# Merge, output projection and expert queries in two parts, the second between the rows of the expert lookup

**Trace summary.** One profiled execution on the slowest core, in us unless ns is written; L12 is line 12 of the kernel. 1 busy time (PEld: TensorE's weight loads), 2 busy tenths in 40 slices (PEclk: granted clock), 3 DMA queues, 4 the chain that ended last, 5 costly groups with the idle time before them and its releaser, 6 DMA issues.

```text
span 2380.2 us, 20989 instructions
## 1 busy us (share of the span) xinstructions
PE 1281.7 (54%) x6770; PEld 733.1 (31%) x6770; DVE 1184.6 (50%) x2777; ACT 247.8 (10%) x586; POOL 1099.2 (46%) x1226
## 2 busy tenths in 40 slices
PE   7997887889999967830543003551005540015523
PEld 5875545678886634410110000110001110001100
DVE  2104424401101467788823998707998419990051
ACT  2213323500000111110000000000000000000000
POOL 0005500000000054237777776777776777767774
PEclk9998897999999987975787555776557785558867
DMA  6215521073221286669999999999999999999997
GB/s 199 72 63 138 167 96 68 17 212 80 57 63 29 86 321 224 242 239 372 409 409 409 410 409 401 400 410 410 410 410 387 398 409 410 409 404 403 409 409 292
DMA packets 278580, 664.34 MB, mean 279 GB/s; under 512 B 36215, under 2 KB 128280, under 8 KB 278463
## 3 DMA queue, kind: packets, MB, share of 16 engines
q0 software_dynamic: 161792, 579.94, 62.1%
q1 hardware_dynamic: 116679, 83.06, 11.9%
HBM read 658.77 MB, written 4.18 MB: 279 GB/s over the span
## 4 chain that ended last, share of the span: by engine, by line
DMA 33%; PE 31%; POOL 14%; issue 8%; DVE 8%; SPq 4%; ACT 1%; DVEq 1%; POOLq 0%; ACTq 0%
PE bank L601 23%; DMA arena<-in_peer_v_dram,arena 17%; POOL arena L568 14%; DMA arena<-in_peer_u_dram,arena 14%; PE bank L1127 5%; DVE arena L1829 5%; PE bank L597 2%; SPq L463 1%; SPq L467 1%; SPq L464 1%; DVEq L1761 1%; PE bank L943 1%; DMA arena<-in_w_peer_q_dram 1%; DMA arena<-in_cache_mem_v_dram 0%; ACT arena L1154 0%
## 5 line engine op out<-in xcount | busy, mean ns | idle before, releaser
L568 POOL DMA_INDIRECT arena<-in_peer_u_dram,arena x544 | 510.8, 939 | 805.9 <-DVE arena L1810 633.5
L601 PE MATMUL bank<-arena 128*128 128x272 f32 (+10 forms) x2780 | 689.6, 407 | 57.9 <-DMA arena<-in_w_peer_q_dram 27.4
L1829 DVE CUSTOM_DVE_ANT_0 arena<-arena,bank 128x1024 f32<-128x1024 f32 x544 | 656.9, 1220 | 67.2 <-DMA arena<-in_peer_u_dram,arena 48.5
L568 POOL DMA_INDIRECT arena<-in_peer_v_dram,arena x544 | 514.6, 946 | 208.0 <-issue 133.3
L1127 PE MATMUL bank<-arena 128*32 128x512 f32 x2176 | 378.0, 828 | 372.8 <-DMA arena<-in_peer_v_dram,arena 372.8
L601 PEld LDWEIGHTS bank<-arena 128*128 128x128 f32 (+2 forms) x2780 | 491.7, 192 | 239.6 <-issue 116.7
L597 PE MATMUL bank<-arena 128*128 128x128 f32 (+5 forms) x774 | 121.1, 302 | 633.1 <-DVE arena L1845 546.9
L597 PEld LDWEIGHTS bank<-arena 128*128 128x128 f32 (+5 forms) x774 | 100.8, 156 | 668.2 <-DVE arena L1845 498.9
L1127 PEld LDWEIGHTS bank<-arena 128*32 128x32 f32 x2176 | 82.7, 132 | 664.4 <-issue 664.4
L1857 DVE TENSOR_TENSOR arena<-arena,bank 128x1024 f32<-128x1024 f32 x5 | 6.1, 1221 | 428.7 <-PE bank L1127 428.7
L1154 ACT ACTIVATE arena<-bank 128x512 f32<-128x512 f32 (+13 forms) x285 | 123.9, 453 | 378.6 <-PE bank L601 238.5
(11 more groups left out here) (151 smaller groups left out, 762.8 us busy)
## 6 DMA issues: line engine op xcount, KB each, us to landing
arena<-in_w_peer_q_dram SPq DMA_DIRECT2D x32, 512.0 KB, 8.9
arena<-in_w_in_dram SPq DMA_DIRECT2D x24, 512.0 KB, 5.9
arena<-in_peer_u_dram,arena POOLq DMA_INDIRECT x544, 13.5
arena<-in_peer_v_dram,arena POOLq DMA_INDIRECT x544, 10.5
arena<-in_cache_kv_latent_dram POOLq DMA_DIRECT2D x64, 128.0 KB
arena<-in_cache_kv_latent_dram SPq DMA_DIRECT2D x64, 128.0 KB, 2.1
arena<-in_w_in_dram SPq DMA_DIRECT2D x6, 1024.0 KB, 6.8
arena<-in_cache_mem_k_dram SPq DMA_DIRECT2D x8, 512.0 KB, 3.8
```

The lines of the kernel that those rows point to most:

```text
L568: pool.indirect_dma_start(out=ring[s % RING], out_offset=None, in_=table[0], in_offset=IndirectOffsetOnAxis(ap=ix, axis=0)).then_inc(land[ ...
L601: last = pe.matmul(dst, lhs(k), rhs(k), start=(k == 0), stop=(k == n - 1))
L1829: dve.tensor_tensor_reduce(ring[s % RING], ring[s % RING], h_dot, 1.0, 0.0, ALU.mult, ALU.add, act_a[:, p % 2, k:k + 1]).then_inc(u_free, 1)
```

**Old kernel.**

| | before |
|---|---|
| time, median of 3 runs | 2384.7 us (2383.54 to 2384.91) |
| profiled execution: its time / span of the trace | 2381.93 us / 2380.2 us |
| TensorE matmul busy | 1281.7 us (54%) |
| VectorE busy | 1184.6 us (50%) |
| GpSimd busy | 1099.2 us (46%) |
| ScalarE busy | 247.8 us (10%) |
| moved by DMA | 664.34 MB, mean 279 GB/s |
| largest shares of the chain of waits | DMA 33%, TensorE 31%, GpSimd 14% |

**Reference program.**

```python
def merge_branches(pool_y, mla_o, mem_o, gates, lp):
    g = sigmoid(gates).reshape(B, T, 3, 1024)          # gates = xn @ w_in[:, 1696:]
    merged = (g[:, :, 0] * (pool_y @ lp['w_pool_out']) + g[:, :, 1] * (mla_o @ lp['w_mla_out'])
              + g[:, :, 2] * (mem_o @ lp['w_x_out']))
    return merged @ lp['w_o']

def peer_ffn(h, lp):                                   # h is rmsnorm(x + merged @ w_o)
    q = einsum('nd,dhc->nhc', h, lp['w_peer_q'])       # 8 heads x 256
    s1, s2 = q[..., :128] @ peer_k1.T, q[..., 128:] @ peer_k2.T
    v1, i1 = top_k(s1, 16); v2, i2 = top_k(s2, 16)
    cand, cidx = all pairs v1 + v2, i1 * 128 + i2
    sc, sel = top_k(cand, 16)
    idx, gate = cidx[sel], softmax(sc)                 # 8 x 16 = 128 experts a token
    a = gelu(einsum('cd,ckd->ck', h, peer_u[idx]))     # 128 rows of 4 KB a token
    return einsum('ck,ckd->cd', gate * a, peer_v[idx]) # 128 more
y = h_before_norm + peer_ffn(...)                      # then the final rmsnorm
```

**Patch.**

`PARTS` splits the tokens into 256 (prompt tiles 1 and 2) and 288 (prompt tiles 3 and 4 and the sample tile). Merge, output projection, norm, transposes, queries and scores are one generator `part(g)` on each of TensorE, ScalarE and VectorE. Part 0 runs through; part 1 is advanced by a `Background` object, unit by unit, at set rows of the lookup: the merge's 48 half units at `u` rows 64 to 124 of the first tile and after each quad of its `v` rows, output projection, norms, transposes and queries at `u` rows of the second tile. Gate, branch, output and query weights are loaded once for each part (the query weights were already loaded twice). The merge's weights lie in four buffers of one branch and block instead of two of three branches, `w_o` in three buffers of 256 columns instead of one of all 1024, the query weights in six instead of three. The ring has 12 buffers instead of 14. VectorE picks a quarter ahead of the products in the first tile, and in later tiles the picks are cut into pieces, with background units between them. The transposes of ids and weights go to the banks of the sums.

```diff
-RING = 14
+RING = 12
+PARTS = ((0, 256, (0, 1)), (256, 288, (2, 3, 4)))
+MERGE = 3 * DK
+LAG = 4
+def background_ticks():
+    u0, v0, u1 = PLACE["u", 0, 0], PLACE["v", 0, 0], PLACE["u", 1, 0]
+    ticks = [u0 + 64 + 4 * h for h in range(16)]
+    ticks += [v0 + 4 * i + 3 for i in range(QUADS)]
+    ticks += [u1 + 4 + 3 * r for r in range(12)]
+    ticks += [u1 + 42 + 2 * t for t in range(3)]
+    ticks += [u1 + 50 + 3 * t for t in range(3)]
+    ticks += [u1 + 62 + 7 * j // 2 for j in range(QJ + 2)]
+    return ticks
+class Background:
+    def advance(self, tick):
+        while self.done < len(TICKS) and TICKS[self.done] <= tick:
+            next(self.units)
+            self.done += 1
...
 SyncE
-            def load_merge(f):
-                if f >= 2:
-                    sp.wait_ge(mg_mm, 3 * (f - 1))
...
+            def load_merge(g, n):
+                f, i = n // 3, n % 3
+                if n >= 4:
+                    sp.wait_ge(mg_mm, MERGE * g + n - 3)
+                elif g == 0:
+                    sp.wait_ge(mo_mm, NB)
+                else:
+                    sp.wait_ge(pq_mm, (12, 13, 15, 16)[n])
...
+            def load_wo(g, q):
+                if q < 3:
+                    sp.wait_ge(mg_mm, MERGE * g + 22 + q)
+                else:
+                    sp.wait_ge(wo_mm, 8 * g + len(PARTS[g][2]))
...
+            def load_queries(g, j):
+                if j < 6:
+                    sp.wait_ge(wo_mm, 8 * g + (j // 2 + 2) * len(PARTS[g][2]))
+                else:
+                    sp.wait_ge(pq_mm, QJ * g + j - 5)
...
 GpSimd
-                    pool.wait_ge(wo_ev, 2 * TILES)
                     pool.memset(zw[:], 0.0).then_inc(z_zero, 1)
...
 TensorE
+            def part(g):
+                c0, w, tiles = PARTS[g]
+                mine = slice(c0, c0 + w)
...
+                for n in range(MERGE):
+                    done, b = MERGE * g + n, 4 + 2 * (n % 2)
+                    src = (pyT, moT, xoT)[n % 3]
+                    pe.wait_ge(ld_mg[n % 4], mg0[n % 4] + 32 * (MERGE // 4 * g + n // 4 + 1))
+                    if done >= 2:
+                        pe.wait_ge(mg_ev, done - 1)
+                    sum_k(bank[:, b, 0:w], lambda k: wmg[:, n % 4, k], lambda k: xnT[:, k, mine], DK).then_inc(mg_gate, 1)
+                    yield
+                    sum_k(bank[:, b + 1, 0:w], lambda k: wmg[:, n % 4, 8 + k], lambda k: src[:, k, mine],
+                          4).then_inc(mg_mm, 1)
+                    yield
+                pe.wait_ge(mg_ev, MERGE * (g + 1))
+                for q in range(4):
+                    pe.wait_ge(ld_wo[q % 3], wo0 + 16 * wo_loads(g, q))
+                    for t, p in enumerate(tiles):
+                        r, n = 8 * g + q * len(tiles) + t, rows((p + 1) % TILES)
...
+                        sum_k(bank[0:n, 4 + r % 4, 0:256], lambda k: mgT[:, k, t * P:t * P + n],
+                              lambda k: wo[:, q % 3, k], DK).then_inc(wo_mm, 1)
+                        yield
...
+            for unit in part(0):
+                pass
+            bg = Background(part(1))
+            for p in range(TILES):
+                u = PLACE["u", p, 0]
+                if p < TILES - 1:
+                    bg.advance(u + (112 if p == 0 else 0))
+                    turn_ids(p)
+                    bg.advance(u + P - 1)
+                    turn_weights(p)
...
+                for i in range(QUADS if p < TILES - 1 else NS // 4):
+                    weigh(p, i)
+                    bg.advance(PLACE["v", p, 4 * i + 3])
...
 VectorE
+            for unit in part(0):
+                pass
+            bg = Background(part(1))
             for q in range(4):
-                if q >= 1:
-                    pick(q)
...
+                for piece in pick(q):
+                    pass
+                if q == 0:
+                    continue
+                k = 32 * q - 32
+                products(0, k, k + 32)
+            products(0, 96, 112)
+            ids_out(0)
+            products(0, 112, P)
             weights(0)
...
             for p in range(1, TILES):
...
-                for n in range(4 * p, min(4 * p + 4, 4 * TILES - 3)):
-                    pick(n)
+                for i in range(QUADS):
+                    n = 4 * p + i // 8
+                    if i % 8 == 0 and n < 4 * TILES - 3:
+                        pieces = pick(n)
+                    if n < 4 * TILES - 3:
+                        next(pieces)
+                    bg.advance(PLACE["v", p - 1, 4 * i + 3] - LAG)
```

More of the change, by code:

```diff
@@ L267, in hybrid_step @@
         otm = at(154, [2, 512])
[L269 to L287, removed]
+        wmg = at(163, [4, 12, P])
+        wo = at(163, [3, DK, 256])
+        wpq = at(163, [6, DK, P])
+        mgT = at(105, [DK, 288])
+        sig = at(114, [2, 288])
+        qp = at(116.25, [2, 288])
+        hall_a, hall_b = at(62.5, [2, D]), at(37, [3, D])
+        hall = [hall_a[:, 0], hall_a[:, 1], hall_b[:, 0], hall_b[:, 1], hall_b[:, 2]]
+        hn_a, hn_b = at(70.5, [2, D]), at(57, [D])
+        hn = [hn_a[:, 0], hn_a[:, 1], hn_b, hn_a[:, 0], hn_a[:, 1]]
+        hnT = xnT
+        sc_a, sc_b = at(78.5, [2, QJ, NKEY]), at(49, [QJ, NKEY])
+        sc_s = at(105, [4, NKEY])
+        scores = [sc_a[:, 0], sc_a[:, 1], sc_b, sc_a[:, 0]]
+        keysT = at(94.5, [2, P])
+        keys = at(95.5, [2, P])
+        zw = at(119, [P, NS])
+        ring = [at(135 + 4 * i, [D]) for i in range(7)] + [at(187 + 4 * i, [D]) for i in range(RING - 7)]
+        hs = at(163, [D])
         h_dot = bank[:, 2:4].rearrange("p a b -> p (a b)")
         idU = at(1, [2, P], U32)
-        idF = at(54.5, [2, P])
-        idT = at(55.5, [2, P], U32)
+        idF = at(100.5, [2, P])
+        idT = at(101.5, [2, P], U32)
         gates = at(4.75, [2, P])
@@ L501, in _ @@
             sp.wait_ge(st_lat, 16 * 4)
[L502 to L510, removed]
+            load_merge(0, 4)
@@ L511, in _ @@
+            sp.dma_start(hall_a[:], x_prompt[0, 0:2 * P].rearrange("(t p) d -> p t d", p=P)).then_inc(ld_hall, 16)
             sp.dma_start(keys[:, 0], peer_k1[0]).then_inc(ld_keys, 16)
             sp.dma_start(keys[:, 1], peer_k2[0]).then_inc(ld_keys, 16)
[L513 to L517, removed]
@@ L518, in _ @@
-            sp.wait_ge(pq_mm, 2 * QJ)
-            sp.dma_start(gfin[:], final_norm.rearrange("(a d) -> a d", a=1).to_broadcast([P, D])).then_inc(ld_gain, 16)
+            sp.dma_start(gfin[:], final_norm.rearrange("(a d) -> a d", a=1).to_broadcast([P, D])).then_inc(ld_gain, 16)
+            for n in range(5, MERGE):
+                load_merge(0, n)
+            for q in range(4):
+                load_wo(0, q)
+            for j in range(QJ):
+                load_queries(0, j)
+            for n in range(MERGE):
+                load_merge(1, n)
@@ new lines, in _ @@
+            for q in range(3):
+                load_wo(1, q)
+            sp.wait_ge(mg_mm, 2 * MERGE)
+            sp.dma_start(hall_b[:, 0:2], x_prompt[0, 2 * P:4 * P].rearrange("(t p) d -> p t d", p=P)).then_inc(ld_hall, 16)
+            sp.dma_start(hall_b[0:NS, 2], x_sample.rearrange("b t d -> (b t) d")).then_inc(ld_hall, 16)
+            load_wo(1, 3)
+            for j in range(QJ):
+                load_queries(1, j)
+            sp.wait_ge(f_out, 1)
+            sp.dma_start(y_p[0, 0:P], hall[0]).then_inc(st_y, 16)
@@ L1096, in _ @@
-            pe.wait_ge(hT_ev, 2 * TILES)
-            for j in range(QJ + 1):
-                if j < QJ:
-                    queries(j)
-                if j >= 1:
-                    key_scores(j - 1)
+            def part(g):
+                c0, w, tiles = PARTS[g]
+                mine = slice(c0, c0 + w)
+                if g == 1:
+                    pe.wait_ge(pq_ev, QJ)
+                    pe.wait_ge(sc_ev, QJ)
+                for n in range(MERGE):
+                    done, b = MERGE * g + n, 4 + 2 * (n % 2)
[9 more added lines that the diff above has]
+                pe.wait_ge(mg_ev, MERGE * (g + 1))
+                for q in range(4):
+                    pe.wait_ge(ld_wo[q % 3], wo0 + 16 * wo_loads(g, q))
+                    for t, p in enumerate(tiles):
+                        r, n = 8 * g + q * len(tiles) + t, rows((p + 1) % TILES)
+                        if r >= 4:
+                            pe.wait_ge(wo_ev, r - 3)
+                        sum_k(bank[0:n, 4 + r % 4, 0:256], lambda k: mgT[:, k, t * P:t * P + n],
+                              lambda k: wo[:, q % 3, k], DK).then_inc(wo_mm, 1)
+                        yield
+                for p in tiles:
+                    yield
+                for t, p in enumerate(tiles):
+                    n = rows((p + 1) % TILES)
+                    pe.wait_ge(h_norm, p + 1)
+                    for c in range(2):
+                        m = 2 * p + c
+                        if m >= 4:
+                            pe.wait_ge(hT_ev, m - 3)
+                        for k in range(4):
```

(177 more changed lines are left out.)

304 lines of the change are left out of this document (99 added, 205 removed).

**Estimate beforehand.** The prediction took the expert lookup's transfers to bound the end: first `v` row at 940 us, 1269 us of fetching and 96 us for second-part weights made 2305 us; 15 us for buffers and waits gave 2320 us, range 2275 to 2385.

**Outcome.** Change in run time: -4.3%.

| | before | after |
|---|---|---|
| time, median of 8 runs each | 2383.6 us | 2281.2 us (2280.1 to 2287.3) |
| ratio | | 0.9574, 95% interval 0.9563 to 0.9584 |
| span of the profiled execution | 2380.2 us | 2273.9 us |

The kernel became 102 us faster. The forecast of 2320 us, range 2275 to 2385, held the time; the gain was larger than the 64 us that it named.

What follows compares the result with a forecast made beforehand.

Steps and rivals of the forecast that it cites:

- The merge before the lookup: Merge ahead of the expert lookup, cut to 288 products of 256 columns: about 125 us instead of 266.5 us.
- The first `v` row of the lookup: Start of the second lookup, from which transfers bind: forecast at 940 us, 171 us earlier than 1111 us.
- The first row: First row of the expert lookup: forecast to leave at about 702 us instead of 829.
- the work from the merge to the first row: Output projection, norm, queries and first pick before the lookup: about 95 us, 79 us in the kernel before.
- The first `u` stage: VectorE's first 128 products with three picks and some merge products: 237 us instead of 282.
- a product: VectorE's product in the first lookup: 1220 + 83 ns each, 167 us for the first 128.
- A pick: VectorE's choice of experts in the first lookup: three of about 18 us, one ahead of the gathers.
- The price of the second weight stream: Second part's merge, output and query weights loaded in the full lookup stretch at 250 GB/s: 96 us given back.
- the 4.2 MB of output weights: Second part's output weights, loaded during the lookup: 12 us of the time given back.
- fewer buffers and for engines waiting for each other: Twelve buffers instead of fourteen, and engines waiting in the interleaved order: an estimated 15 us.
- The strongest way to a slower kernel: Units between lookup rows delay buffer releases, leaving half of 250 us TensorE work unhidden: 2430 us; chance of slower 0.09.

**Why the prediction was right, and where its terms were off.**

The main cause of the measured outcome: half of the merge left the path ahead of the expert lookup and runs between the lookup's rows, where TensorE had room. The merge before the lookup went from 266.5 us to 124.6 us, and the first row of the lookup left at 683.2 us instead of 829.1. With the second part's merge alone put back ahead of the first products, the kernel took 2372.2 us, so 91 of the 102 us were gone.

The 102 us are what is left of a gain and a price. The first `v` row of the lookup, from which on the kernel before is bound by transfers, left at 895.0 us instead of 1110.8, 216 us earlier, and from there to the end the kernel took 110 us more (which makes 106 us between the two profiled executions). The forecast had 171 us and 111 us, so it fell short on the gain.

The first row was forecast for 702 us and left at 683. The merge was sized rightly (125 us). Its start came 10 us earlier, because four units' weights are asked for during the attention, and the work from the merge to the first row took 87 us, not 95.

The first `u` stage (the first tile's 128 `u` rows) was forecast at 237 us instead of 282 and took 212. This is the term that was mis-sized most, by three errors. The forecast charged a product 1220 + 83 ns, 167 us for 128, but the two instructions overlap, and where no row is missing the products start 1.14 us apart:

```profile
709.65 1.22 DVE L1871 CUSTOM_DVE_ANT_0 arena<-arena,bank 128x1024 f32<-128x1024 f32 x1 [0.19 <-issue]
710.79 0.08 DVE L1871 DVE_READ_ACCUMULATOR2_ANT arena<- 128x1 f32 x1
710.79 1.22 DVE L1871 CUSTOM_DVE_ANT_0 arena<-arena,bank 128x1024 f32<-128x1024 f32 x1
```

Two blocks of 32 took 36.6 us each, so 128 need 146 us, 20 less than forecast. A pick took 21.5 us, not 18, which makes 11 us more for three. And the stage ends with the issue of the next stage's first row, as a buffer comes free, 12 rows before the last product: that row left at 895.0 us, and the last product ended at 911.4 us, which the sum left out. The direction was right, and a good part of it is the order of the picks: with the first tile's picks put back right before their products the kernel took 2321.8 us, 41 us more. Of these 26 us are waits for rows; 15.5 us are a wait for the copy of the first tile's tokens, which the order of the picks otherwise covers. The 91 us of the merge's place and the 41 us of the picks' order are each the loss from one thing put back, and they do not add up to the gain.

The price of the second weight stream was forecast at 96 us, and 15 us were added for fewer buffers and for engines waiting for each other: 111 us, and 110 were measured. That this sum held is in part luck. At the forecast's own 250 GB/s the 4.2 MB of output weights take 17 us and not the 12 that it names, so its terms make 101 us. In the next three stages (the first tile's `v` rows, the second tile's `u` and `v` rows) the weights' queue moved 12.1, 12.0 and 2.1 MB at shares of 20.2, 19.2 and 3.4%, which is 88 us of the engines' time against 2 us in the kernel before. So the bytes cost about 86 us, less than forecast, and about 24 us are other costs, more than forecast.

With the second part's loads cut to an eighth to a quarter of their bytes and all products kept, the kernel took 2185.2 us, 96 us less; with the products cut to their first blocks and all loads kept it took 2274.7 us, 7 us less. So the price is that of the transfers and of waiting for them, and not of TensorE's time. What the places of TensorE's pieces between the rows would cost without late weights, no run shows. Twelve buffers instead of fourteen cost nothing that shows: the stages after the background take 767.6 us against 770.5, though no run changed the ring alone.

The largest of the other costs that shows is at the end of the second stream. The last query weights come late, TensorE's queries end at 1345 us, and the second tile's first quad stands behind them in TensorE's order; GpSimd stops for 30.7 us, and the transfer engines stand at a share of 0.05 for 16 us. With the query loads alone cut the kernel took 2243.1 us, 38 us less, of which an estimated 26 to 29 us are their volume (7.3 MB at 283 or 250 GB/s).

The strongest way to a slower kernel, 2430 us because units between the rows hold back the buffers at a low granted clock, did not happen. TensorE was busy 162 of 212 us in the first `v` stage, at a granted clock of 0.90, and cutting its work to 113 us shortened the stage by 3 us.

**What to carry to other kernels.**

When a long stretch is bound by transfers and an engine idles in it, move that engine's work from ahead of the stretch into it; price the move by the bytes it brings into the full stretch, not by the engine's time (here 142 us of TensorE went off the path, and the bytes and their waits took most of the 110 us given back). Where weights must be streamed again for it, put the last of them so that nothing in the main work stands behind them in an engine's order. A stage that fetches ahead needs its indices one step early: indices computed right before their use leave the engine waiting for the landings, here 26 us in one stage. Before summing the busy times of two instructions of one engine, look in the timeline at how far apart they start.

**What the runs showed of the hardware.**

Two DMA queues that both had work got the same number of packets (5642 and 5641 in the 60 us from 1240 us, 6579 and 6581 in the 70 us from 930 us), though one queue's packets held seven times the bytes: weights in rows of 512 bytes got 47 GB/s beside lookup rows of 4 KB. Their price in engine time did not rise with it: 157 GB/s at a share of 0.61 in the first merge is 257 GB/s at a full share, and beside the lookup 12.1 MB took 20.2% of 212 us, 43 us or 283 GB/s, about the 46 us by which the first `v` stage grew. Lookup rows of 4 KB alone ran at 410 GB/s and a share of 1.03.

The issue of a load on SyncE's queue stretched when loads followed each other beside the rows, from 0.4 and 0.6 us for a unit's two loads to 5.3 and 11.8 us, so this unit needed 17 us of SyncE alone. The rows by themselves did not stretch it: at 845 us, share 1.02, the first two loads after a pause still took 0.37 and 0.59 us.

VectorE's product of 1.22 us and the 0.08 us instruction that reads its sum do not add up: where no row was missing, a new product started every 1.14 us.

With more work on TensorE the work that was there took less time. In the first `v` stage the row weighing took 821 ns an instruction in the kernel before (granted clock 0.77), 635 ns after (0.90), and 848 ns with the background's products cut (0.71). The three groups, in this order:

```profile
L1127 PE MATMUL bank<-arena 128*32 128x512 f32 x472 | 81.2, 821 | 76.9 <-DMA arena<-in_peer_v_dram,arena 76.9
```

```profile
L1157 PE MATMUL bank<-arena 128*32 128x512 f32 x480 | 61.9, 635 | 18.1 <-DMA arena<-in_peer_v_dram,arena 17.9
```

```profile
L1158 PE MATMUL bank<-arena 128*32 128x512 f32 x480 | 85.6, 848 | 48.2 <-DMA arena<-in_peer_v_dram,arena 48.2
```
